# VectorE adds the tiles of squares before TensorE sums them, the split of the first weights moves, and the output accumulator is set by transposes

**Profiler page.** One profiled execution on the slowest core, in us unless ns is written; L12 is line 12 of the kernel. 1 busy time (PEld: TensorE's weight loads), 2 busy tenths in 40 slices (PEclk: granted clock), 3 DMA queues, 4 the chain that ended last, 5 costly groups with the idle time before them and its releaser, 6 DMA issues.

```text
span 1291.7 us, 16702 instructions
## 1 busy us (share of the span) xinstructions
PE 1225.0 (95%) x6772; PEld 641.7 (50%) x6772; DVE 427.0 (33%) x902; ACT 342.3 (27%) x516; POOL 258.5 (20%) x121
## 2 busy tenths in 40 slices
PE   7999999999989999999999999999999999999997
PEld 6999999999943333333333333333333333333332
DVE  6999699543332111122111121111111112111112
ACT  6675597455321111111111111111111111111101
POOL 5998576987300000000000000000000000000000
PEclk9999999999989999999999999999999999999999
DMA  6765444774789999999999999999999999999995
GB/s 235 207 197 190 163 145 150 256 249 134 311 351 429 428 402 430 428 428 428 428 428 429 429 428 428 428 429 428 429 428 429 428 428 429 428 429 428 429 428 225
DMA packets 88459, 463.49 MB, mean 359 GB/s; under 512 B 9378, under 2 KB 62754, under 8 KB 63714
## 3 DMA queue, kind: packets, MB, share of 16 engines
q1 hardware_dynamic: 87986, 461.65, 87.8%
q10 hardware_dynamic: 432, 1.26, 0.3%
HBM read 461.84 MB, written 1.05 MB: 358 GB/s over the span
## 4 chain that ended last, share of the span: by engine, by line
PE 62%; DMA 24%; DVE 10%; ACT 3%; issue 1%; SPq 0%; DVEq 0%; ACTq 0%
PE bank L1027 23%; PE bank L808 18%; DMA after_val<-in_exp_w_up 13%; PE bank L1050 12%; DMA ring<-in_exp_w_up 11%; PE y_ps L990 2%; PE bank L1040 1%; DVE sig L1469 1%; DVE sig L1472 1%; DVE sig L1466 1%; DVE sig L1467 1%; ACT lru_a L735 1%; PE bank L970 1%; PE bank L778 1%; PE bank L984 1%
## 5 line engine op out<-in xcount | busy, mean ns | idle before, releaser
L1027 PE MATMUL bank<-ring,lru_a 128*64 128x512 f32 x1248 | 279.3, 597 | 23.1 <-DMA ring<-in_exp_w_up 19.2
L479 POOL TENSOR_TENSOR w_lo<-ring,w_hi 128x1024 fp32r<-128x1024 f32 x104 | 252.6, 2459 | 83.1 <-ACT w_hi L497 59.1
L1027 PEld LDWEIGHTS bank<-ring,lru_a 128*64 128x64 f32 x1248 | 87.9, 137 | 205.4 <-issue 161.8
L1466 DVE TENSOR_SCALAR sig<-bank 128x512 f32<-128x512 f32 x32 | 22.1, 691 | 477.9 <-PE bank L1027 477.9
L808 PE MATMUL bank<-x_hi,w_hi 128*128 128x256 f32 x512 | 143.9, 281 | 3.1 <-DVE h_lo L1100 1.7
L1050 PE MATMUL bank<-ring,lru_a 128*64 128x512 f32 x656 | 145.9, 595 | 0.0
L743 ACT ACTIVATE sg<-sig 128x512 f32<-128x512 f32 x32 | 20.2, 630 | 473.1 <-DVE sig L1466 473.1
L808 PE MATMUL bank<-x_hi,w_lo 128*128 128x256 f32 x512 | 142.9, 279 | 0.0
L808 PE MATMUL bank<-h_lo,w_hi 128*128 128x256 f32 x448 | 125.6, 280 | 0.0
L808 PEld LDWEIGHTS bank<-x_hi,w_hi 128*128 128x128 f32 x512 | 96.3, 188 | 4.7 <-issue 2.6
L748 ACT ACTIVATE lru_a<-bank 128x512 f32<-128x512 f32 x32 | 19.2, 599 | 297.9 <-PE bank L1050 297.9
(11 more groups left out here) (277 smaller groups left out, 1485.2 us busy)
## 6 DMA issues: line engine op xcount, KB each, us to landing
ring<-in_exp_w_up SPq DMA_DIRECT2D x78, 2048.0 KB, 31.8
ring<-in_exp_w_down SPq DMA_DIRECT2D x41, 2048.0 KB, 35.2
after_glu<-in_exp_w_up SPq DMA_DIRECT2D x16, 2048.0 KB, 30.8
after_xT<-in_exp_w_up SPq DMA_DIRECT2D x16, 2048.0 KB, 31.9
after_val<-in_exp_w_up SPq DMA_DIRECT2D x16, 2048.0 KB, 33.3
ring<-in_w_in SPq DMA_DIRECT2D x24, 1024.0 KB, 5.2
after_glu<-in_exp_w_down SPq DMA_DIRECT2D x8, 2048.0 KB, 35.0
after_xT<-in_exp_w_down SPq DMA_DIRECT2D x7, 2048.0 KB, 35.3
```

Of the source, the lines that this page charges most:

```text
L479: pool.tensor_tensor(w_lo[n % PRE_SLOTS][:, ks, :], pre_slot[n % PRE_SLOTS][:, ks, :], w_hi(n)[:, ks, :], ALU.subtract).then_inc(w_lo_read ...
L1027: last = nc.tensor.matmul(dst[CAP * half:CAP * (half + 1), :], xg[:, k % 4, CAP * (k // 4):CAP * (k // 4 + 1)], w[:, 2 * F * row + col + 5 ...
L1466: nc.vector.tensor_scalar(gc, bank_g[:], LIMIT, None, ALU.min).then_inc(gclip_ready, 1)
```

**Old kernel.**

| what | value |
|---|---|
| time, median of 3 | 1291.85 us (1291.34 to 1294.58) |
| the profiled execution: its time, its span | 1293.56 us, 1291.7 us |
| PE busy | 1225.0 us, 95% of the span |
| DVE busy, ACT busy, POOL busy | 427.0, 342.3, 258.5 us |
| the chain that ended last, by engine | PE 62%, DMA 24%, DVE 10%, ACT 3%, issue 1% |
| matmuls of the chunks (L808) | 512 + 512 + 448, 280 ns each in the records |
| first expert's matmuls (L1027) begin | 373.94 us |

**Reference program.**

```python
h = rms_norm(x, norm_mix_g)
z = h @ w_in              # x_rnn | g_rnn | c_val | c_gate | two merge gates
xc = depthwise_conv(x_rnn, 4 taps)
y_a = (rg_lru_bidirectional(xc, ...) * gelu(g_rnn)) @ w_rnn_out
c = depthwise_conv(c_val * sigmoid(c_gate), 31 taps)
y_b = silu(layer_norm(c)) @ w_conf_out
x = x + (sigmoid(g_A) * y_a + sigmoid(g_B) * y_b) @ w_out
h = rms_norm(x, norm_xa_g)
x = x + cross_attention(h, rms_norm(mem, norm_mem_g), w_q, w_kv, w_o)
h = rms_norm(x, norm_ffn_g)
x = x + moe_ffn(h, ...)   # router, top 4 of 32 clamped-SwiGLU experts
out = rms_norm(x, final_norm_g)
```

**Modification.**

- DVE adds the four tiles of each half of the squares of x (two additions), and TensorE multiplies ones with the two results, two matmuls in place of eight; twelve small matmuls run ahead of them. For mem, DVE reduces the eight tiles of squares to one and TensorE does one matmul in place of eight. `sum_m2` moves from behind cg 0 to behind xr 0, in the program and in the order of the banks.
- ACT splits the first half of cg 0 before the root of `sum_x2` and the second half behind it, then cv 0, then the tiles of x, then xr 0, then squares mem. The load of mem is issued behind the second chunk of weights and not behind the first. The root of `sum_m2` comes behind the sigmoid of cg 0.
- DVE's preparation of index tables moves from the start of the kernel to behind the sum for the layer norm.
- The merge-gate chunks ga 0 and ga 1 both run ahead of the first recurrence gates, and ga 2 alone between them and the second.
- The residual is put into the output accumulator by transposes (`is_transpose=True`) in place of matmuls with the identity, and the last of them comes behind a small matmul of the router's bias.

```diff
--- before.py
+++ after.py
@@ -65,10 +65,10 @@
 
 WEIGHTED = ("cg", "cv", "xr", "gr", "k", "v", "ga", "gb", "ya", "yb", "wo", "q", "o")
 PRODUCTS = (
-    [("sum_x2", 0), ("cg", 0), ("sum_m2", 0)] + [(n, 0) for n in ("cv", "xr", "gr")]
+    [("sum_x2", 0), ("cg", 0), ("cv", 0), ("xr", 0), ("sum_m2", 0), ("gr", 0)]
     + [(n, i) for i in range(1, 4) for n in ("cg", "cv", "xr", "gr")] + [("k", i) for i in range(4)]
-    + [("ga", 0)] + [(n, i) for i in range(2) for n in ("ra0", "ri0")]
-    + [("ga", 1), ("ga", 2)] + [(n, i) for i in range(2, 4) for n in ("ra0", "ri0")]
+    + [("ga", 0), ("ga", 1)] + [(n, i) for i in range(2) for n in ("ra0", "ri0")]
+    + [("ga", 2)] + [(n, i) for i in range(2, 4) for n in ("ra0", "ri0")]
     + [("ln_mean", 0), ("ga", 3), ("gb", 0), ("ln_var", 0), ("gb", 1), ("gb", 2), ("ra1", 0), ("ri1", 0), ("gb", 3)]
     + [(n, i) for i in range(1, 4) for n in ("ra1", "ri1")]
     + [("yb", i) for i in range(4)] + [("v", 0)] + [("ya", i) for i in range(4)]
@@ -169,6 +169,7 @@
         ghot = sig[:, 1, T:2 * T].rearrange("p (t n e) -> p t n e", t=TT, n=TOP)
         par = sb("par", [P, KT, N_PAR])
         csum = sb("csum", [P, T])
+        csum_b = lru_u[:, 0, :]
         ident = sb("ident", [P, P])
         ones = sb("ones", [P, P])
         before = sb("before", [P, P])
@@ -377,7 +378,7 @@
 
             for n in range(len(CHUNKS)):
                 load_projection(n)
-                if n == 0:
+                if n == 1:
                     sp.dma_start(memT, memT_d).then_inc(mem_in, 16)
                 if n == 8:
                     sp.wait_ge(zeroed, 2)
@@ -512,16 +513,16 @@
                 a.activation(lru_a[:, ks, :], xT[:, ks, :], ACT.Square).then_inc(x_sq, 1)
             a.wait_ge(lam_abs, 1)
             a.activation(lam[:, 2], lam_ps[:, 0], ACT.Exp).then_inc(lam_exp, 1)
-            split_w("cg", 0)
             a.wait_ge(consts, CONSTS)
             a.activation(fin[:, 2:3], ones[:, 0:1], ACT.Sqrt)
+            split_w("cg", 0, (0,))
             root(1, stat("sum_x2"))
+            split_w("cg", 0, (1,))
+            split_w("cv", 0)
             split_x(lru_h, h_ready, h1_hi)
+            split_w("xr", 0)
             a.wait_ge(mem_in, 16)
             a.activation(lru_u[:], memT, ACT.Square).then_inc(m_sq, 1)
-            split_w("cv", 0)
-            split_w("xr", 0)
-            root(2, stat("sum_m2"))
 
             def copy_v(i):
                 wait_product(a, "v", i)
@@ -540,12 +541,15 @@
                 a.activation(sig[:, i % 2], ps("cg", i)[:], ACT.Sigmoid).then_inc(sig_ready, 1)
                 split_after("cg", i)
                 if i == 0:
+                    split_after("cv", 0)
+                    root(2, stat("sum_m2"))
+                    split_after("xr", 0)
                     for k in range(KT):
                         a.wait_ge(mem_ready, k + 1)
                         a.activation(lru_hi[:, k, :], mem_ps(k), ACT.Copy)
                         a.activation(memT[:, k, :], mem_ps(k), ACT.Copy).then_inc(mem_kept, 1)
-                split_after("cv", i)
                 if i > 0:
+                    split_after("cv", i)
                     a.wait_ge(glu_ready, i + 1)
                     if i >= 2:
                         a.wait_ge(conv_ready, i - 1)
@@ -553,7 +557,8 @@
                 wait_product(a, "xr", i)
                 a.activation(xr[:, 2 * i:2 * i + 2, LRU_LEFT:LRU_LEFT + T], pair(ps("xr", i)),
                              ACT.Copy).then_inc(xr_ready, 1)
-                split_after("xr", i)
+                if i > 0:
+                    split_after("xr", i)
                 a.wait_ge(xr_ready, i + 1)
                 if i >= 2:
                     a.wait_ge(xc_ready, i - 1)
@@ -619,9 +624,9 @@
             a.wait_ge(glu_ready, 4)
             merge_gate("ga", 0)
             split_after("ga", 0)
-            lru_sigmoids(0, (0, 1))
             merge_gate("ga", 1)
             split_after("ga", 1)
+            lru_sigmoids(0, (0, 1))
             a.wait_ge(conv_ready, 4)
             merge_gate("ga", 2)
             lru_sigmoids(0, (2, 3))
@@ -768,16 +773,6 @@
                     pe.wait_ge(*read[PRODUCTS[n - NBANK]])
                 return bank[n % NBANK]
 
-            def sum_channels(name, src, squared):
-
-                dst = product_bank(name)
-                ready, pieces = squared
-                for k in range(KT):
-                    if k % (KT // pieces) == 0:
-                        pe.wait_ge(ready, k // (KT // pieces) + 1)
-                    last = nc.tensor.matmul(dst[:, 0:T], ones[:], src[:, k, :], start=k == 0, stop=k == KT - 1)
-                last.then_inc(product, 1)
-
             def sum_partitions(name, n):
 
                 pe.wait_ge(summed, n)
@@ -814,7 +809,14 @@
                               token_major=True)
 
             pe.wait_ge(consts, CONSTS)
-            sum_channels("sum_x2", lru_a, (x_sq, 2))
+            for i in range(12):
+                nc.tensor.matmul(bank_a[:, 0:P], ones[:], ident[:], start=True, stop=True)
+            dst = product_bank("sum_x2")
+            for half in range(2):
+                pe.wait_ge(summed, half + 1)
+                last = nc.tensor.matmul(dst[:, 0:T], ones[:], csum[:] if half == 0 else csum_b, start=half == 0,
+                                        stop=half == 1)
+            last.then_inc(product, 1)
 
             for i in range(12):
                 nc.tensor.matmul(bank_a[:, 0:P], ones[:], ident[:], start=True, stop=True)
@@ -822,8 +824,8 @@
                 for name in ("cg", "cv", "xr", "gr"):
                     project_parts(name, i, h1_parts,
                                   arrives=(lambda k: (h1_done, k + 1)) if (name, i) == ("cg", 0) else None)
-                    if (name, i) == ("cg", 0):
-                        sum_channels("sum_m2", lru_u, (m_sq, 1))
+                    if (name, i) == ("xr", 0):
+                        sum_partitions("sum_m2", 3)
             for i in range(4):
                 project_parts("k", i, mem_parts, arrives=(lambda k: (mem_done, k + 1)) if i == 0 else None)
 
@@ -838,16 +840,16 @@
                         last.then_inc(product, 1)
 
             project_parts("ga", 0, h1_parts)
+            project_parts("ga", 1, h1_parts)
             pe.wait_ge(lruw_in, 16 * 8)
             pe.wait_ge(xc_ready, 4)
             lru_gates_of(0, (0, 1))
-            project_parts("ga", 1, h1_parts)
             project_parts("ga", 2, h1_parts)
             lru_gates_of(0, (2, 3))
-            sum_partitions("ln_mean", 1)
+            sum_partitions("ln_mean", 4)
             project_parts("ga", 3, h1_parts)
             project_parts("gb", 0, h1_parts)
-            sum_partitions("ln_var", 2)
+            sum_partitions("ln_var", 5)
             project_parts("gb", 1, h1_parts)
             project_parts("gb", 2, h1_parts)
             lru_gates_of(1, (0,))
@@ -864,7 +866,7 @@
             project_v(2)
 
             dst = product_bank("sum_x1")
-            pe.wait_ge(summed, 3)
+            pe.wait_ge(summed, 6)
             for t in range(TT):
                 last = nc.tensor.matmul(dst[:, t:t + 1], csum[:, t * P:(t + 1) * P], ones[:, 0:1], start=True, stop=True)
             last.then_inc(product, 1)
@@ -911,7 +913,8 @@
                 for k in (2 * i, 2 * i + 1):
                     for t in range(TT):
                         last = nc.tensor.matmul(y_ps[:, t, k * P:(k + 1) * P], xT[:, k, t * P:(t + 1) * P], ident[:],
-                                                start=k % 4 == 0, stop=False, skip_group_check=True)
+                                                start=k % 4 == 0, stop=False, is_transpose=True,
+                                                skip_group_check=True)
                 if i % 2:
                     last.then_inc(y_set, 1)
                 for k in (2 * i, 2 * i + 1):
@@ -928,11 +931,10 @@
                     logitT_bank = product_bank("logitT")
                 if i >= 1:
                     set_out(i - 1)
-            set_out(3).then_inc(product, 1)
             dst = product_bank("logit")
-
             nc.tensor.matmul(dst[:, TT * P:TT * P + NE], ones[0:1, :], rb_row[:], start=True,
                              stop=True).then_inc(chunk_used, USED_BASE)
+            set_out(3).then_inc(product, 1)
             pe.wait_ge(logitT_ready, 1)
             for t in range(TT):
                 last = nc.tensor.transpose(dst[:, t * P:(t + 1) * P], lgT[:, t * P:(t + 1) * P], ident[:])
@@ -1108,29 +1110,28 @@
                     if k > 0:
                         lo_part(parts[1], tmp[:, k - 1:k, :], parts[0], slice(k - 1, k), (hi_ready, k), done)
 
-            v.wait_ge(consts, CONSTS)
-            step(nc.vector.tensor_copy(iota_f[:], iota_i[:]))
-            step(nc.vector.tensor_scalar(iota_c[:], iota_f[:], float(CAP), float(CAP), ALU.is_ge, ALU.mult))
-            step(nc.vector.tensor_tensor(iota_c[:], iota_f[:], iota_c[:], ALU.subtract))
```

(36 more changed lines are left out.)

**Outcome.** New time over old: 1.0024, so close to no change.

| | before | after |
|---|---|---|
| median time | 1291.67 us (20 runs) | 1296.06 us (20 runs) |
| ratio of after to before | | 1.0024, 95% interval 1.0017 to 1.0030 |
| profiled execution: its time, its span | 1293.56, 1291.7 us | 1294.18, 1292.5 us |
| PE busy, DVE busy | 1225.0, 427.0 us | 1223.6, 434.3 us |

The kernel became slower, by 3.1 us (0.0024 x 1291.67; 2.2 to 3.9 by the interval). The two medians stand further apart, 4.4 us; the ratio with its interval is what is used here. The forecast was 1288.2 us.

A forecast was written before the change was run, and what follows sets the result against it. Up to 374 us TensorE was taken as the bound, with stretches paced by ACT and DVE; 0.9 + 1.2 + 1.8 = 3.9 us saved, less a little for the clock, gave 1288.2 us, range 1284.5 to 1291.5.

The forecast's parts named there:

- The first chunk begins 1 us earlier: Start, ahead of cg 0: ACT sets the root, near 11.2 us against 13.4; first chunk begins at 16.1 against 17.1.
- The first three chunks take 5.6 us each, so the sum over mem ends near 33.4: Sum over mem on TensorE: costs 0.4 us, not 3.72, but behind three chunks ends at about 33.4, not 27.06.
- TensorE must pause about 4 us ahead of cg 1, for the gated product: cg 1 waits for glu, starts near 43.0 against 43.9; TensorE idles about 4 us, only 0.9 of 5 us remains.
- A little for the clock after the pause: Behind the pause ahead of cg 1: a little off the 3.9 us gain for TensorE's clock, no size given.
- VectorE's convolutions run 5 us late and their idle time takes that: DVE's convolutions run 5 us late; its idle time behind them, 8.9 us, takes that and the moved tables.
- The gates give 1.2 us, the transposes 1.8: Gates: ACT's table load hidden, wait of 1.4 us goes, minus 1.2; output: transposes in place of identity matmuls, minus 1.8.
- The way to slower, 1296 us: Clock falls in the pause, stays low over several chunks; late DVE holds back ACT's splits every round; 1296 us; slower 0.09.

**Why the prediction was wrong.**

The measured kernel is 3.1 us slower than before (ratio 1.0024), where 3 to 4 us faster was forecast. The main cause: ScalarE now splits the weights of cv 0 ahead of the tiles of x, so GpSimd makes their low part just when VectorE makes the low parts of x (`h_lo`). Such a subtraction has two SBUF inputs, and it took 2.19 us beside the working GpSimd in place of 0.41. The first chunk crawled, and TensorE's clock stood at 0.50 until about 25 us. Moving this split alone in the kernel before made it 5.2 us slower (ratio 1.0040), though part of that (0.8 us) is ScalarE coming later to the tiles of x; putting VectorE's input into PSUM in the changed kernel, with GpSimd as busy as ever, brought the subtractions to 0.42 us and gave back 4.4 us (ratio 0.9990). Behind it came a second loss, a pause of TensorE of 3.8 us that had been foreseen, with 1.8 us of low clock.

By point (cg 0, cv 0, xr 0, gr 0 are the first four chunks of matmuls, cg 1 the fifth, which reuses the PSUM bank of cv 0; mem is the second normalized input):

- *The first chunk begins 1 us earlier* (root limited by ACT, weights ahead of x): right in size, 16.01 and not 17.14. What it hung on was another thing: the root was written at 11.1 us as forecast, but the weights of cv 0 landed only at 12.49, their split took 2.0 us, and then the first subtraction took 1.01 in place of 0.41. TensorE was empty for 3.4 us ahead of its first matmul, and for 1.7 before the change.
- *The first three chunks take 5.6 us each, so the sum over mem ends near 33.4*: this is the step that failed. It ended at 38.97. The first twelve matmuls took 4.9 us (16.01 to 20.92) in place of 1.4, as three subtractions took 5.4 us in all in place of 1.2, and the 132 matmuls behind them took 17.59 us in place of 15.4, as they ran at 1.2 GHz for part of the way: 3.5 + 2.2 = 5.7 us, which is the miss. The forecast had no term for either. The run with the tile in PSUM showed the end of gr 0 5.7 us earlier (38.9 against 44.6 us: the start of cg 1 less the wait ahead of it; 0.7 of that lies ahead of the first matmul).
- *TensorE must pause about 4 us ahead of cg 1, for the gated product*: right in mechanism, 3.8 us. The cause named for it, the place of the sum behind three chunks, was the smaller part of it. Moved one chunk earlier, the sum let cg 1 begin only 0.8 us sooner, as VectorE's own queue (reduction of the squares of mem 3.98 us, constants 6.6 us) runs to 38.2. From the end of the sum to the end of the gated product took 9.4 us, where 9.6 was forecast.
- *A little for the clock after the pause*: mis-sized. The 18 chunks behind it took 1.8 us more than at full pace, and 4.1 us more in the run with the tile in PSUM, in which the pause was 4.4 us long.
- *VectorE's convolutions run 5 us late and their idle time takes that*: they began 10.3 us late, at 48.4 against 38.0. At the recurrence gates this cost nothing; TensorE was late there as well. With the pause taken away (the gated product made ahead of the scaling of mem), ScalarE waited 11.4 us for the next gated product and TensorE 2.2 us for weights, and the time fell by only 1.3 us, with intervals that overlap (ratio 1.0014, 1.0004 to 1.0023).
- *The gates give 1.2 us, the transposes 1.8*: right, 1.3 (the stretch fell from 4.87 to 3.54 us) and 1.5 (the loss fell from 4.9 us at the o chunks to 3.4 at the logits). Alone in the kernel before these two parts made it 2.7 us faster (ratio 0.9979, 0.9970 to 0.9989).
- *The way to slower, 1296 us: the clock stays low over several chunks behind the pause, and the late VectorE holds back ScalarE's splits in every round*: the median was 1296.06, but by luck. The low clock ended at about 52.8 us, within the first chunk behind the pause, and the 18 chunks behind the pause took only the 1.8 us more.

In the traces: 5.7 us lost in the first chunk and at the head of the second, 3.8 in the pause, 1.8 by the clock behind it; won are 1.1 by the earlier start, 3.85 by the shorter sum and the gap ahead of it (27.06 - 17.14 - 5.62 - 0.45), 1.3 at the gates and 1.5 at the output. That is 11.3 against 7.8, a loss of 3.5 us; the logits came 3.4 us later.

The Trainium skill has a rule on the held subtraction, in the page "SBUF — State Buffer", section "Who interferes with whom": a VectorE instruction with two SBUF inputs contends with a GpSimd instruction that reads SBUF, and the pair of ports that the two engines share is an exclusive lock. The trace agrees: two of the held subtractions took 2.19 us, a GpSimd instruction 2.46 in the mean, and with one input in PSUM nothing was held.

That TensorE runs at one of two levels is seen in its rows: matmuls of 0.41 us in stretches of 0.50 and of 0.28 at 1.00. By the Trainium skill, page "TensorE: Matmul & The Clock Gate", section "What's actually happening", the gate follows how busy the engine has lately been. The traces agree: both low stretches came with an empty one, of 3.4 us ahead of the first chunk and of 3.8 us ahead of the fifth.

What stays open: the changed kernel without both losses, start and pause, was not run. The contention and the clock at the start were not taken apart by a run either; the 3.5 and 2.2 us above are read from one trace. In a run with the tile in PSUM and the sum over mem one chunk earlier, the clock was at 0.50 behind an empty stretch of 2.7 us though no subtraction was held, and TensorE took about 1.0 us longer up to the end of gr 0 than with the clock at 1.00. So the low clock of the start is not the contention's work alone.

**What to carry to other kernels.**

Before work is moved ahead "to fill an idle engine", look at what its follow-up engine will then overlap with: here the free engine was GpSimd, and its idleness was what let VectorE's two-input subtractions run in 0.41 us. An input in PSUM takes such an instruction out of the way. And where a stage has a late engine (here VectorE), taking away one pause of TensorE may only uncover the next wait on the same late engine: compare the start of that engine's long work (here the convolutions, 38.0 against 48.4) before pricing the pause.

**What the runs showed that was not expected.**

- VectorE's subtraction of 128x256 with both inputs in SBUF takes 0.41 us alone and up to 2.19 us beside GpSimd's 2.46 us subtraction; with one input in PSUM it takes 0.42 us at the same time.
- A pause of TensorE cost more time behind it, through the granted clock (0.53 from 44 to 48 us with the tile in PSUM), and not in step with its length: pauses of 3.3, 3.5, 3.8 and 4.4 us ahead of the same 18 chunks cost 1.8, 2.9, 1.8 and 4.1 us.
- The reduction of eight tiles to one (128x2048 to 128x256) takes 3.98 us of VectorE, in place of 3.3 us of TensorE: a matmul of ones with the eight tiles had been 3.72 us, with the one 0.45.
